# The SSM output stage's matrix transfers issued by GpSimd instead of SyncE

### What is the reference?

```python
def _bidir_ssm(u_lat, u_ctx, a_bar, b_bar, c_mat, d_skip, need_ctx_out):
    ...
    sc_f = _diag_scan(uc, a_bar[0], b_bar[0], None, False)
    sc_b = _diag_scan(uc, a_bar[1], b_bar[1], None, True)
    sl_f = _diag_scan(ul, a_bar[0], b_bar[0], sc_f[:, -1], False)
    sl_b = _diag_scan(ul, a_bar[1], b_bar[1], sc_b[:, 0], True)
    y_lat = ((_readout(sl_f, c_mat[0]) + _readout(sl_b, c_mat[1])).reshape(Bn, L, D_SSM)
             + d * u_lat.astype(jnp.float32))
    ...
s_l = _glu(y_l, w_glu[l], b_glu[l])
```

### What was edited?

In both layers SyncE's loop over the eight groups, with its waits and its 64 transfers, goes to GpSimd, behind the end of its scan (`rec_done`) and ahead of its loads of the gate rows. SyncE goes on from the weight units of layer 0 to those of layer 1 without the loop, and waits once for the last lag blocks of layer 1 before it loads the router's weights and the first expert unit.

```diff
@@ -2147,6 +2147,15 @@
                         pool.wait_ge(pool_step, n)
                 pool_n[0] = n
                 pool.nop().then_inc(rec_done, 1)
+                for q in range(8):
+                    x = q % 3
+                    for side in range(2):
+                        banks.released(pool, ("kb", l, q, side))
+                    if q >= 3:
+                        banks.wait(pool, ("y", l, q - 3))
+                    for t in range(0, T):
+                        pool.dma_start(MI[t * H:(t + 1) * H, x, :, :],
+                                       KB[:, x, :, 7 - t:15 - t, :].rearrange("p g t h -> p g (t h)")).then_inc(mi_loaded[x], 16)
 
                 for x in range(2):
                     pool.wait_ge(g_stored[x], 128 * (l + 1))
@@ -2235,15 +2244,8 @@
 
             for l in range(L):
                 load_to(RAW[("glu", l)] + 2)
-                for q in range(8):
-                    x = q % 3
-                    for side in range(2):
-                        banks.released(sp, ("kb", l, q, side))
-                    if q >= 3:
-                        banks.wait(sp, ("y", l, q - 3))
-                    for t in range(T):
-                        sp.dma_start(MI[t * H:(t + 1) * H, x, :, :],
-                                     KB[:, x, :, 7 - t:15 - t, :].rearrange("p g t h -> p g (t h)")).then_inc(mi_loaded[x], 16)
+            for side in range(2):
+                banks.released(sp, ("kb", 1, 7, side))
             sp.dma_start(WR[:, :, :], a["w_router"][0].rearrange("(k p) e -> p k e", p=P)).then_inc(ld_wr, 16)
             sp.dma_start(BR[:, :], a["b_router"][0].partition_broadcast(P)).then_inc(ld_wr, 16)
             first_unit(0)
```

### What did one profiled run look like?

The page is one execution under the profiler, slowest core; times in us unless marked ns, Lnnn a source line. Parts: engine busy times, 40 slices in busy tenths (PEclk is TensorE's granted clock), DMA queues, the critical chain, the costliest instruction groups (busy, mean ns, idle before and its releaser), DMA issues.

```text
span 2518.9 us, 29433 instructions
## 1 busy us (share of the span) xinstructions
PE 2128.4 (84%) x10959; PEld 1714.8 (68%) x10959; DVE 1620.5 (64%) x1815; ACT 1160.2 (46%) x1126; POOL 302.1 (12%) x321
## 2 busy tenths in 40 slices
PE   4979866686989999589746769999999999999994
PEld 1657746575777777467535658787878787878783
DVE  3483375255355544655742478888888888888886
ACT  2222241224212222323412347777777777777774
POOL 2025920011100000023930110000000000000000
PEclk9979987797999999789967879999999999999997
DMA  8556201351722222157113549999999999999993
GB/s 265 193 203 205 97 1 43 93 199 52 234 84 79 89 90 94 67 187 255 61 24 117 179 174 385 348 381 340 381 338 387 332 391 337 384 341 378 339 387 120
DMA packets 251783, 544.76 MB, mean 216 GB/s; under 512 B 13896, under 2 KB 66976, under 8 KB 251552
## 3 DMA queue, kind: packets, MB, share of 16 engines
q1 hardware_dynamic: 231968, 487.69, 54.3%
q0 software_dynamic: 8176, 32.25, 4.0%
q10 hardware_dynamic: 11552, 23.64, 2.5%
HBM read 519.38 MB, written 27.30 MB: 217 GB/s over the span
## 4 chain that ended last, share of the span: by engine, by line
PE 66%; DVE 11%; ACT 6%; issue 5%; DMA 5%; POOL 4%; SPq 2%; ACTq 0%; DVEq 0%; POOLq 0%
PE bank L459 57%; ACT split L1029 3%; DMA raw<-in_w_mod 2%; DVE split L1417 2%; PE bank L491 2%; SPq L2245 2%; POOL ssm_state L2121 1%; PE bank L721 1%; PE bank L916 1%; POOL scan_tmp L2117 1%; POOL scan_tmp L2116 1%; DVE block_in_f L1884 1%; POOL scan_tmp L2119 1%; DVE norm_tmp L1584 1%; DVE YA L1841 1%
## 5 line engine op out<-in xcount | busy, mean ns | idle before, releaser
L1417 DVE TENSOR_TENSOR split<-raw,split 128x2048 fp32r<-128x2048 f32 x221 | 511.1, 2322 | 360.0 <-ACT split L1029 359.2
L459 PE MATMUL bank<-split,block_in 128*128 128x512 f32 x2688 | 643.6, 396 | 23.9 <-DVE block_in L1422 16.1
L459 PEld LDWEIGHTS bank<-split,block_in 128*128 128x128 f32 x2688 | 505.7, 190 | 136.3 <-issue 19.9
L1029 ACT ACTIVATE split<-raw 128x2048 fp32r<-128x2048 f32 x221 | 422.4, 1916 | 236.4 <-PE bank L459 224.9
L459 PE MATMUL bank<-HT,split 128*128 128x512 f32 (+1 forms) x1824 | 382.5, 372 | 7.4 <-DVE HT L1422 3.7
L459 PEld LDWEIGHTS bank<-HT,split 128*128 128x128 f32 x1824 | 322.1, 192 | 65.5 <-DVE HT L1422 4.1
L459 PE MATMUL bank<-split,block_hidden 128*128 128x512 f32 x1344 | 314.9, 390 | 0.0
L459 PEld LDWEIGHTS bank<-split,block_hidden 128*128 128x128 f32 x1344 | 251.5, 188 | 52.4
L459 PE MATMUL bank<-split,HT 128*128 128x512 f32 (+1 forms) x816 | 179.6, 383 | 29.9 <-DVE HT L1422 25.0
L459 PEld LDWEIGHTS bank<-split,HT 128*128 128x128 f32 x816 | 148.1, 202 | 63.4 <-DVE HT L1422 26.1
L459 PE MATMUL bank<-split,hidden 128*128 128x512 f32 x528 | 130.8, 407 | 16.1 <-DVE YA L1872 15.3
(11 more groups left out here) (339 smaller groups left out, 2292.6 us busy)
## 6 DMA issues: line engine op xcount, KB each, us to landing
raw<-in_w_exp_up SPq DMA_DIRECT2D x56, 1024.0 KB, 7.9
raw<-in_w_mod SPq DMA_DIRECT2D x48, 1024.0 KB, 6.7
raw<-in_w_exp_down SPq DMA_DIRECT2D x48, 1024.0 KB, 7.2
raw<-in_w_exp_gate SPq DMA_DIRECT2D x40, 1024.0 KB, 7.4
raw<-in_w_in SPq DMA_DIRECT2D x26, 1024.0 KB, 5.3
exp_small<-in_w_exp_gate SPq DMA_DIRECT2D x24, 1024.0 KB, 7.4
exp_tok<-in_w_exp_gate SPq DMA_DIRECT2D x24, 1024.0 KB, 7.6
exp_x<-in_w_exp_up SPq DMA_DIRECT2D x24, 1024.0 KB, 7.5
```

The lines of the kernel that those rows point to most:

```text
L459: ins = nc.tensor.matmul(outp, lhs(x, w), rhs(x, w), start=start and j == 0, stop=stop and j == 2)
L1029: nc.scalar.activation(split[:, slot, 0, :], src, ACT.Copy).then_inc(w_round, 1)
L1417: V_.tensor_tensor(split[:, slot, 1, :], src, split[:, slot, 0, :].bitcast(F), ALU.subtract).then_inc(w_split, 1)
```

### How fast was the old version?

| | |
|---|---|
| time, median of 3 runs | 2518.6 us (2516.54 to 2519.58) |
| the profiled execution: its time / its span | 2520.75 us / 2518.9 us |
| granted TensorE clock, mean | 0.915 |
| PE / DVE / ACT / POOL busy, share of span | 84% / 64% / 46% / 12% |
| chain that ended last | PE 66%, DVE 11%, ACT 6%, issue 5%, DMA 5%, POOL 4%, SPq 2% |
| the changed transfers issued | 392.5 to 453.5 us (layer 0), 1296.3 to 1358.1 us (layer 1) |

### What was expected?

The prediction took the serial issue of about eight groups in the SSM output stage to lie on the path; issue gain less later landing netted between 0 and 2.4 us, so 2518 us, range 2509 to 2540 us.

### Faster or slower?

The kernel needs nearly the same time, 0.4% less.

| | before | after |
|---|---|---|
| time, median of 6 runs | 2517.57 us (2514.75 to 2521.28) | 2506.8 us (2504.08 to 2514.09) |
| ratio, 95% interval | | 0.996 (0.9944 to 0.9975) |
| span of the profiled execution | 2518.9 us | 2512.3 us |

The kernel became faster by 10.8 us (0.4%), against a forecast of no change at 2518 us with a range that began at 2509.

What follows compares the result with a forecast made beforehand.

Steps and rivals of the forecast that it cites:

- what bounds the stage: SSM output stage: a loop of dependences with the groups' issues on the path; TensorE waits 8 times, 31.0 us in all.
- GpSimd's scan does not stand in the way: Before the first group: TensorE's read-out waits for GpSimd's scan anyway, so moving the issues there adds little.
- the gate rows' loads come later: Behind the eight groups instead of ahead: harmless, as their first use is some 25 us after the stage.
- the price of a group's issue: Eight issues per group: 4.8 us on SyncE, 4.4 to 4.6 us on GpSimd, a gain of 0.1 to 0.4 us.
- how many issues are on the path: SSM output stage: the issue of about eight groups, four a layer, lies on the path that sets the end.
- the landing: Small transfers' landing: 2.1 us from GpSimd against 2.0 from SyncE, giving 0.1 us back per group.
- the strongest objection: GpSimd's issue grows with 64 pieces to 0.785 us: 13 us more with landings, 2532 us; VectorE could stretch it; slower 0.35.
- the free SyncE changes nothing: SyncE's queue after the change: weight loads it can now issue early were not waited for, so no gain from them.

### Why the prediction missed a gain of 10.8 us

**The main cause.** In the SSM output stage a group of eight small transfers is issued one by one, and TensorE's read-out waits for the last of them to land. Issuing a group took SyncE longer than GpSimd. SyncE starts a transfer every 0.64 us and GpSimd every 0.50 us, which is 1.0 us over the seven distances between the first and the last of a group, and four slow issues of SyncE on the path added 3.8 us in the profiled execution. TensorE's waits ahead of the read-outs fell from 37.4 to 30.9 us over both layers. The two stages, from VectorE's first read matrix to the store of the output, fell from 152.2 to 142.9 us. The dose confirms it: with four transfers of each group issued by each engine the waits fell to 17.6 us, the stages to 126.3 us, and the kernel was 23.4 us faster than before, though SyncE was as bound to the loop as before; 5.9 us of the stages' 25.9 was less TensorE time. With GpSimd issuing in layer 0 alone, the stage there gained 8.6 us, 2.7 of it less TensorE time, and that of layer 1 only 1.3.

**Right: what bounds the stage.** The prediction put the issue of the groups on the path that sets the end. It also held that GpSimd's scan does not stand in the way. Both were so: GpSimd idled 126.9 us before the groups, for the lag blocks. That the gate rows' loads come later was harmless too, as their first use lies 48 us behind their issue in layer 0 (450.3 and 498.1 us) and 35 us in layer 1 (1348.3 and 1383.4 us).

**Wrong: the price of a group's issue.** This step made the forecast "no change". It multiplied the duration of an issue, 0.595 us, by eight for SyncE. The engine's rate is the distance from start to start, 0.64 us. For GpSimd it took 0.548 to 0.580 us from other loads; these transfers took 0.512 us and were 0.50 apart. The step's gain of 0.1 to 0.4 us a group is 1.0 us by the distances. What a group on the path really gave, in windows with nearly the same clock and TensorE time, was 0.7 us in layer 0 and 1.0 us in layer 1, where one slow issue of SyncE accounts for 0.5. Part of the difference is GpSimd's later start: its first issue came 0.29 us behind the end of VectorE's last lag block at 411.06 us, SyncE's 0.03 us behind it at 408.73 us. That pick-up was not in the sum.

**Wrong: how many issues are on the path.** The sum had four groups a layer, from eight waits taken as 4 to 5 us each. Of these eight, six were 4.0 to 5.3 us, and the other two 2.6 and 0.3 us; two more, 3.3 and 4.3 us ahead of the first read-out of each layer, stand in the profile as issue. On the path before were the first, third and fifth group and then, back to back, the last two: five groups a layer. In the window from the last group's read matrices to the store, the tail, sixteen issues count; it gave 3.4 us in layer 0, 1.5 us of it time in which TensorE itself was less busy.

**Missed: SyncE's slow issues.** Their maximum of 1.929 us stood beside the median in the profile before, and the sum put it at nothing. On the path one issue took 1.93 us in layer 0, and three took 1.56, 1.08 and 1.62 us in layer 1: 3.8 us more than four of 0.60 us. GpSimd had none above 0.601 us. What makes SyncE's slow ones was not found; they also occurred with four transfers on it (maximum 1.817 us).

**Wrong: the landing.** The prediction took 0.1 us back for a later landing. The usual landing came 0.1 us earlier, 1.9 us against 2.0, though single ones on the path came later (2.8 us in layer 0's last group, up to 5.8 us in layer 1's). The Trainium skill, "DMA: Bandwidth & Descriptors", section "Specifications", gives a first-byte latency of about 1 us for GpSimd's path and about 0.6 us for SyncE's. By that page alone the usual landing would have come later; the measurement decides, and it did not.

**Right: the strongest objection had no substance.** The fear was that 64 pieces would cost GpSimd 0.785 us an issue, or that VectorE would stretch the issue. The longest of 128 issues took 0.601 us, and VectorE was at work beside many of them (from 411.17 us on beside the group issued at 411.06 us). The Trainium skill, "SBUF — State Buffer", section "Who interferes with whom", infers that VectorE's two-operand products leave the making of descriptors alone; the trace agrees.

**Wrong: that the free SyncE changes nothing.** Its loads were not waited for, but they can get in the way of other transfers. In layer 1 the change itself causes such a collision: the first expert unit is loaded at 1343.6 us, in front of the last landings, which take up to 5.8 us, and the tail gained nothing there. Holding that load back until the last read-out shortened the tail by 1.2 us and lengthened the store behind it by 3.3 us, and the kernel took 2507.9 us, which can't be told from the change. In layer 0 the free SyncE issues its weight loads long before the stage (the last at 299.2 us; the stage begins at 386.0). With the engine changed and SyncE held back in both layers until the last lag blocks, two weight loads of 1 MB ran into layer 0's last groups. TensorE waited 7.1 us there instead of 3.6, and the tail took 22.9 us instead of 19.3. That kernel was still 6.6 us faster than before (2512.4 us), against 10.8 with SyncE free; the intervals of the two ratios, 0.9963 to 0.9988 and 0.9944 to 0.9975, overlap.

**What stays open.** The stages' gain of 9.3 us in one execution is 6.5 us of waits and 2.6 us of less TensorE time, and the latter came with more of the read-outs at the upper clock level. The clock differs between kernels in a stretch that their edits leave alone (17.7 us against 20.2 up to the fourth group's read matrices of layer 0), so how much of that share belongs to the change was not settled. Nor was the difference of 4.2 us between the gains with SyncE free and held: layer 0's tail took 3.6 us more, but the two stages together were as long in both traces (142.2 and 142.9 us). The gate rows' loads moved too, from ahead of the first group to behind the last, and no run separates that. The first group's landings took at most 2.5 us before, against 2.0 as usual, so an estimate from this is a worth of at most 0.5 us a layer.

### What carries over to other kernels?

Where small transfers are issued in a row and the last is waited for, price them by the distance from start to start on the issuing engine, for the shape at hand, and read the maximum beside the median. Splitting the row over two engines' queues was worth more here than choosing the faster one: four and four gave 23.4 us where the faster engine gave 10.8. When an engine is freed from a waiting loop, look at what it issues next, and which landings that will meet.

### What did the runs show that was not expected?

GpSimd issued these transfers of 16 partitions faster (0.512 against 0.595 us) and more evenly (at most 0.601 against 1.929 us) than SyncE.

A 1 MB load beside them stretched 32 KB landings from 1.9 us to a median of 4.2 us, with a maximum of 5.8 us. Two such loads, with the gate rows' beside them, gave a median of 5.5 us over 16 transfers. The loads and the small transfers, in the run with SyncE held (437 to 452 us):

```profile
raw<-in_w_branch_attn SPq DMA_DIRECT2D x1, 1024.0 KB, 5.4
raw<-in_w_branch_ssm SPq DMA_DIRECT2D x1, 1024.0 KB, 9.6
chunk_mats<-lag_blocks POOLq DMA_DIRECT2D x16, 32.0 KB, 5.5
```

The clock at which one read-out of a group runs is worth some 2.5 us by itself. After the change the first read-out of layer 0 ran at the lower level (1.2 GHz, a granted clock of 0.50 from 400.8 to 406.1 us); the pairs of matmuls are 0.43 us apart:

```profile
402.97 0.64 PE L741 MATMUL bank<-read_mats,ssm_state 128*64 128x128 f32 x2
403.39 0.63 PE L739 MATMUL bank<-chunk_mats,chunked_u 128*64 128x128 f32 x2
```

With SyncE held it ran at the upper level (2.4 GHz, a granted clock of 1.00 from 398.8 to 401.5 us), 0.22 us apart, and the stretch up to the fourth group's read matrix took 17.7 us instead of 20.2, without a difference in the program there but for SyncE's queue:

```profile
399.89 0.38 PE L741 MATMUL bank<-read_mats,ssm_state 128*64 128x128 f32 x2
400.11 0.38 PE L739 MATMUL bank<-chunk_mats,chunked_u 128*64 128x128 f32 x2
```
